# The boundary between two layers, tile by tile: order of the last output unit, the norm, the first input units and their weight splits

## Chip, core and metric

The kernel runs on one core of one Trainium2 chip: TensorE for matrix products, VectorE, ScalarE and GpSimd for the rest, SyncE for most of the DMA queue. The metric is the device time of one execution in microseconds (us).

## What is computed

One step of a two-layer decoder trunk on 256 prompt tokens and 8 sequences of 8 sample tokens (T = 320 columns), in float32. Layer 0 mixes with windowed attention and a gated recurrence, layer 1 with a short gated convolution. The change lies between the two: the output product of layer 0, the normalisation with shift and scale of layer 1, the input product of layer 1.

```python
for layer in range(DEPTH):
    mod = (cond @ ada_w[layer] + ada_b[layer])[:, None, :]
    shift, scale, gate = jnp.split(mod, 3, axis=-1)
    h = rms_norm(x, norm_w[layer]) * (1 + scale) + shift
    ...                                   # even: attention + recurrence, proj = h @ w_in, mix @ w_out
    x = x + gate * out                    # odd: u, g_in, g_out, z = split_cols(h @ w_in, ...)
```

## The kernel before

Activations lie transposed, 16 tiles (KC) of 128 features by 320 columns. A **unit** is 256 output columns of one weight: two PSUM banks (m = 0, 1), four **quarters** (q) of 512 KB, each of four k tiles. Float32 products are made of three: a weight quarter `raw` is split by ScalarE into a rounded part `wh` (`split_hi`) and by VectorE into the rest `wl` (`split_lo`), h likewise into `hh` and `hl`, and TensorE does wh*hh, wh*hl, wl*hh. There is one buffer per quarter number, so a quarter of the next unit can be split when TensorE has released the old one (`quarter_used`), and its `raw` reloaded when the split is done (`lo_ready`). Output units of layer 0 (`out0`, u = 0 to 7, number 26 + u) use pproj banks 0 and 1 or 2 and 3 in turn; the units of layer 1's input (`in1`, steps i = 0 to 7 of four units k, from number 34) the same.

Beside this runs the product cond @ ada_w in 48 **groups** of 32 small matmuls (`ada_accumulate`, line 633), 2 MB of weights each, one group per unit; `ada_accumulate_gap` takes groups 41 and 42 from buffers of their own (`adaw_gap`) between the layers.

Every engine works its list in order, and the order is written out by hand. At the boundary it is, before the change:

- TensorE: unit 33 (`unit`, lines 658 to 660), group 40, `norm_sum` (ones times the sum of squares `ssq`, line 752), groups 41 and 42, `first_units` (the first two in1 units, quarter by quarter in turn, lines 1115 to 1117), the third unit. Group 43 comes at the start of in1 step 1.
- VectorE: `residual` of the last two tiles (lines 2135 to 2139), `add_squares` (2154), mean and Newton steps in `token_norm` (1739, 1730 to 1734), then per pair of tiles `modulate` (1753 normalise, 1758 and 1760 on the sample columns) and `low_part` (1764, makes `hl`, signals `h_ready`).
- ScalarE: `x1_squares` (1512), `token_rsqrt` (1273, 1275), per pair `modulate` (1289 shift and scale of the prompt columns, 1293 makes `hh`). Quarter 3 of unit 34 is split after the second pair; the quarters of unit 35 after all pairs.
- SyncE: two gap groups behind unit 31's loads, unit 33's quarters with group 40 ahead of the last, then units 34, 35 and on; group 43 in in1 step 0.

## Time and profile before

| | us |
|---|---|
| median of 3 runs (lowest to highest) | 1331.48 (1331.09 to 1332.65) |
| the profiled execution | 1332.64 |
| its span, first to last instruction | 1331.0 |
| TensorE busy / VectorE / ScalarE / GpSimd | 1302.3 / 741.0 / 568.4 / 70.7 |
| mean granted TensorE clock, share of full | 0.994 |

The rows further down come from this profiled execution; times in them count from the start of its span. A row of a timeline gives start and duration in us, engine and source line, operation, tile written and tiles read, partitions by columns; in brackets is how long the engine stood idle before it and which instruction released it. Matmuls are pipelined, so one row's duration is longer than the distance to the next.

### The profile page before, as it was taken

How to read it: one execution, taken by the hardware profiler on the slowest of the kernel's cores; microseconds unless marked ns; L12 is line 12 of the kernel's file. 1: busy time of each engine (PE TensorE's matmuls, PEld its weight loads, DVE VectorE, ACT ScalarE, POOL GpSimd, SP SyncE). 2: the span in 40 equal slices, each digit the busy share in tenths (PEclk: the TensorE clock that was granted, in tenths of full speed). 3: DMA queues.
4: the chain of work that ended last, by engine and by line, in shares of the span. 5: the costliest groups of instructions: out<-in, count | busy, mean ns of one | idle time of the engine just before them, and what ended most of it. 6: DMA issues, size and time to landing. Idle time of an engine off the chain costs nothing.

```text
span 1331.0 us, 25444 instructions
## 1 busy us (share of the span) xinstructions
PE 1302.3 (98%) x10250; PEld 1205.1 (91%) x10250; DVE 741.0 (56%) x1462; ACT 568.4 (43%) x852; POOL 70.7 (5%) x137
## 2 busy tenths in 40 slices
PE   6899999999999999999999899999999999999999
PEld 3688898888898889899999799999999999999998
DVE  2445577665778787856444844544445355454442
ACT  3443355465646565564323633333332333333332
POOL 5000003000011111000000000000000000000000
PEclk9899999999999999999999999999999999999999
DMA  9999896465566767578796264655646444544552
GB/s 312 332 374 342 284 346 213 159 197 200 180 234 206 244 211 252 180 253 282 255 357 228 76 220 136 207 188 158 218 131 222 137 150 128 168 148 146 165 162 66
DMA packets 200932, 281.80 MB, mean 212 GB/s; under 512 B 9738, under 2 KB 164659, under 8 KB 200195
## 3 DMA queue, kind: packets, MB, share of 16 engines
q1 hardware_dynamic: 192802, 258.71, 58.3%
q0 software_dynamic: 4720, 18.89, 4.3%
q10 hardware_dynamic: 3306, 2.72, 0.7%
q8 instruction: 77, 1.26, 0.4%
q14 instruction: 27, 0.22, 0.0%
HBM read 269.66 MB, written 12.47 MB: 212 GB/s over the span
## 4 chain that ended last, share of the span: by engine, by line
PE 93%; DVE 3%; DMA 2%; ACT 1%; issue 1%; ACTq 0%; DVEq 0%
PE pproj L658 15%; PE pproj L660 15%; PE pproj L659 15%; PE pproj L676 8%; PE pproj L678 7%; PE pproj L677 7%; PE bank L633 7%; PE pproj L726 2%; PE pproj L728 2%; PE pproj L727 2%; PE pproj L770 1%; PE bank L935 1%; DMA raw<-in_even_w_in 1%; DMA acts<-in_state_conv 1%; PE bank L997 1%; PE bank L968 1%
## 5 line engine op out<-in xcount | busy, mean ns | idle before, releaser
L1663 DVE TENSOR_TENSOR wl<-raw,wh 128x1024 fp32r<-128x1024 f32 x180 | 219.6, 1225 | 276.3 <-ACT wh L1208 274.5
L658 PE MATMUL pproj<-hh,wh 128*128 128x320 f32 x1152 | 357.2, 310 | 0.0
L660 PE MATMUL pproj<-hh,wl 128*128 128x320 f32 x1152 | 356.0, 309 | 0.0
L659 PE MATMUL pproj<-hl,wh 128*128 128x320 f32 x1152 | 355.9, 309 | 0.0
L1208 ACT ACTIVATE wh<-raw 128x1024 fp32r<-128x1024 f32 x180 | 190.3, 1059 | 344.0 <-PE pproj L660 333.0
L658 PEld LDWEIGHTS pproj<-hh,wh 128*128 128x128 f32 x1152 | 216.2, 188 | 4.2 <-issue 4.1
L659 PEld LDWEIGHTS pproj<-hl,wh 128*128 128x128 f32 x1152 | 216.2, 188 | 0.0
L660 PEld LDWEIGHTS pproj<-hh,wl 128*128 128x128 f32 x1152 | 216.2, 188 | 0.0
L1227 ACT ACTIVATE wh<-raw 128x1024 fp32r<-128x1024 f32 x116 | 122.3, 1057 | 205.0 <-PE pproj L678 137.9
L676 PE MATMUL pproj<-hh,wh 128*128 128x320 f32 x640 | 205.0, 320 | 0.0
L678 PE MATMUL pproj<-hh,wl 128*128 128x320 f32 x640 | 198.2, 310 | 0.0
L677 PE MATMUL pproj<-hl,wh 128*128 128x320 f32 x640 | 198.1, 310 | 0.0
L1680 DVE TENSOR_TENSOR wl<-raw,wh 128x1024 fp32r<-128x1024 f32 x116 | 141.6, 1221 | 53.1 <-ACT wh L1227 52.7
L676 PEld LDWEIGHTS pproj<-hh,wh 128*128 128x128 f32 x640 | 120.7, 189 | 19.2 <-issue 18.2
L677 PEld LDWEIGHTS pproj<-hl,wh 128*128 128x128 f32 x640 | 120.9, 189 | 0.0
L678 PEld LDWEIGHTS pproj<-hh,wl 128*128 128x128 f32 x640 | 120.6, 188 | 0.0
L726 PE MATMUL pproj<-hh,wh 128*128 128x320 f32 x256 | 83.3, 325 | 3.9 <-DVE hl L1764 3.9
L727 PE MATMUL pproj<-hl,wh 128*128 128x320 f32 x256 | 80.3, 313 | 0.0
L728 PE MATMUL pproj<-hh,wl 128*128 128x320 f32 x256 | 80.2, 313 | 0.0
L633 PE MATMUL bank<-adaw,cond 128*32 128x256 f32 x1216 | 76.9, 389 | 0.0
L658 PE MATMUL pproj<-yh,wh 128*128 128x320 f32 x224 | 69.7, 311 | 0.0
L660 PE MATMUL pproj<-yh,wl 128*128 128x320 f32 x224 | 69.2, 309 | 0.0
(353 smaller groups left out, 1669.6 us busy)
## 6 DMA issues: line engine op xcount, KB each, us to landing
adaw<-in_ada_w SPq DMA_DIRECT2D x152, 512.0 KB, 6.8
raw<-in_odd_w_in SPq DMA_DIRECT2D x128, 512.0 KB, 3.8
raw<-in_even_w_in SPq DMA_DIRECT2D x104, 512.0 KB, 5.2
ada<-in_ada_w SPq DMA_DIRECT2D x32, 512.0 KB, 9.1
raw<-in_even_w_out SPq DMA_DIRECT2D x32, 512.0 KB, 5.8
raw<-in_odd_w_out SPq DMA_DIRECT2D x32, 512.0 KB, 3.5
s<-in_state_hgrn POOLq DMA_DIRECT2D x8, 512.0 KB, 5.1
out_sh_s<-s POOLq DMA_DIRECT2D x8, 512.0 KB, 4.4
```

Source lines behind the costliest of these rows:

```text
L633: last = mm(bank[0][32 * j:32 * j + 32, 0:UC], cond[:, k, :], buf[:, j, :], start=(k == 0), stop=(k == 15), skip_group_check=True)
L658: mm(out, wh[:, q, k, cs], oph[:, kk, :], start=(kk == 0), stop=False)
L659: mm(out, wh[:, q, k, cs], opl[:, kk, :], start=False, stop=False)
L660: last = mm(out, wl[:, q, k, cs], oph[:, kk, :], start=False, stop=(kk == KC - 1))
L676: mm(out, wh[:, n % 4, k, cs], hh[:, kk, :], start=(kk == 0), stop=False)
L677: mm(out, wh[:, n % 4, k, cs], hl[:, kk, :], start=False, stop=False)
L678: last = mm(out, wl[:, n % 4, k, cs], hh[:, kk, :], start=False, stop=(kk == KC - 1))
L726: mm(out, wh[:, n % 4, k, cs], hh[:, kk, :], start=(k == 0), stop=False)
L1208: A(wh[:, q], raw[:, q], ACT.Copy).then_inc(hi_ready, 1)
L1227: A(wh[:, n % 4], raw[:, n % 4], ACT.Copy).then_inc(hi_ready, 1)
L1663: tt(wl[:, q], raw[:, q], wh[:, q].bitcast(F32), ALU.subtract).then_inc(lo_ready, 1)
L1680: tt(wl[:, n % 4], raw[:, n % 4], wh[:, n % 4].bitcast(F32), ALU.subtract).then_inc(lo_ready, 1)
```

## The change

- SyncE loads group 43 as a third gap group, ahead of unit 33's quarters, after a wait for the last sample state's store (`hs_out`), since its buffer lies over that state. The load in in1 step 0 goes, and TensorE takes the group behind groups 41 and 42.
- The last output unit does its first tile (m = 0) through all of k, then the second; a quarter is released in the second pass.
- Residual and square of the last two tiles are done one at a time; their squares are summed by TensorE (`norm_sum_last`) into the bank of the sum instead of by VectorE. Order on TensorE: unit 33, sum, sum of tile 14, group 40, sum of tile 15, groups 41 to 43, first units.
- Splits of unit 34's quarters go between these steps; quarter 3 on VectorE stands between mean and Newton steps.
- Tiles 0 and 1 of h are made one at a time, the others in pairs with the normalising of the next pair ahead of the low part of the last.
- The first two in1 units go through k together: per tile of h both units' both banks, 12 matmuls.
- Unit 35's quarters are split between the pairs of tiles: two after pair 3, two after pair 5 on ScalarE.

```diff
-    adaw_gap = [sb(f"adaw_gap{n}", [P, 4, QK, UC], F32, o_acts + (C_Y * T + n * 4 * QK * UC) * 4) for n in range(2)]
+    adaw_gap = [sb(f"adaw_gap{n}", [P, 4, QK, UC], F32, o_acts + (C_Y * T + n * 4 * QK * UC) * 4) for n in range(3)]
...
+        def load_gap(n):
+            for s in range(4):
+                sp.dma_start(ada_dst(adaw_gap[n][:, s], 41 + n), ada_src(41 + n, s)).then_inc(s_ag[n], 16)
...
+                if 2 * i + p == 7:
+                    sp.wait_ge(hs_out, 16 * HH)
+                    load_gap(2)
...
-            for s in range(4):
-                sp.dma_start(ada_dst(adaw_gap[n][:, s], 41 + n), ada_src(41 + n, s)).then_inc(s_ag[n], 16)
+            load_gap(n)
...
-        in1(0, True)
+        in1(0, False)
...
-                pe.wait_ge(ss_done, KC)
-            mm(bank[2][:, 0:T], ones[:], ssq, start=True, stop=True).then_inc(ss_sum, 1)
+                pe.wait_ge(ss_done, KC - 2)
+            mm(bank[2][:, 0:T], ones[:], ssq, start=True, stop=(layer == 0)).then_inc(ss_sum, 1)
+        def norm_sum_last(m):
+            pe.wait_ge(m_sq, m + 1)
+            mm(bank[2][:, 0:T], ones[:], hb[:, m, :], start=False, stop=(m == 1)).then_inc(ss_sum, 1)
...
+        def last_out0():
+            U = U_OUT0 + 7
+            pe.wait_ge(bank_free[1], U // 2 + BOFF)
+            for m in range(2):
+                out = pproj[:, 2 + m, 0:T]
+                cs = slice(m * P, m * P + P)
+                for q in range(4):
+                    if m == 0:
+                        pe.wait_ge(lo_ready, 4 * U + q + 1)
+                    for k in range(QK):
+                        kk = QK * q + k
+                        mm(out, wh[:, q, k, cs], hh[:, kk, :], start=(kk == 0), stop=False)
+                        mm(out, wh[:, q, k, cs], hl[:, kk, :], start=False, stop=False)
+                        last = mm(out, wl[:, q, k, cs], hh[:, kk, :], start=False, stop=(kk == KC - 1))
+                    if m == 1:
+                        last.then_inc(quarter_used, 1)
+                    elif q == 3:
+                        last.then_inc(m_dot, 1)
...
-                if u < 7:
-                    ada_accumulate(33 + u)
+                if u == 7:
+                    last_out0()
+                    continue
+                ada_accumulate(33 + u)
...
+        norm_sum(1)
+        norm_sum_last(0)
         ada_accumulate(40)
-        norm_sum(1)
-        for n in range(2):
+        norm_sum_last(1)
+        for n in range(3):
...
-            for n, (u, q) in enumerate(FIRST_IN1):
-                pe.wait_ge(lo_ready, 4 * U_IN1 + n + 1)
-                for m in range(2):
-                    out = pproj[:, 2 * u + m, 0:T]
-                    cs = slice(m * P, m * P + P)
-                    for k in range(QK):
-                        kk = QK * q + k
-                        if m == 0 and k % 2 == 0:
-                            pe.wait_ge(h_ready, 2 * KC + kk + 2)
-                        mm(out, wh[:, n % 4, k, cs], hh[:, kk, :], start=(kk == 0), stop=False)
-                        mm(out, wh[:, n % 4, k, cs], hl[:, kk, :], start=False, stop=False)
-                        last = mm(out, wl[:, n % 4, k, cs], hh[:, kk, :], start=False, stop=(kk == KC - 1))
-                last.then_inc(quarter_used, 1)
+            for q in range(4):
+                pe.wait_ge(lo_ready, 4 * U_IN1 + 2 * q + 2)
+                for k in range(QK):
+                    kk = QK * q + k
+                    pe.wait_ge(h_ready, 2 * KC + (kk + 1 if kk < 2 else kk // 2 * 2 + 2))
+                    for u in range(2):
+                        n = 2 * q + u
+                        for m in range(2):
+                            out = pproj[:, 2 * u + m, 0:T]
+                            cs = slice(m * P, m * P + P)
+                            mm(out, wh[:, n % 4, k, cs], hh[:, kk, :], start=(kk == 0), stop=False)
+                            mm(out, wh[:, n % 4, k, cs], hl[:, kk, :], start=False, stop=False)
+                            last = mm(out, wl[:, n % 4, k, cs], hh[:, kk, :], start=False, stop=(kk == KC - 1))
+                        if k == QK - 1:
+                            last.then_inc(quarter_used, 1)
...
-            if static and i > 0:
-                ada_accumulate(42 + i, i + 33)
+            if static and i > 1:
+                ada_accumulate(42 + i, i + 32)
...
+        def modulate_tile(e):
+            sh = mods[:, 48 + e, 0:1]
+            act.wait_ge(t_nrm, e + 1)
+            A(hb[:, e, 0:SEQ], hb[:, e, 0:SEQ], ACT.Identity, bias=sh, scale=s1[:, e, 0:1]).then_inc(t_aff, 1)
+            act.wait_ge(t_hb, e + 1)
+            act.wait_ge(t_aff, e + 1)
+            A(hh[:, e, :], hb[:, e, :], ACT.Copy).then_inc(t_hi, 1)
...
-                around(U_OUT0 + u, lambda: x1_squares(u), hold=(u == 7))
+                if u == 7:
+                    for m in range(2):
+                        act.wait_ge(m_x, m + 1)
+                        A(hb[:, m, :], acts[:, C_X1 + 14 + m, :], ACT.Square).then_inc(m_sq, 1)
+                        if m == 0:
+                            for q in range(3):
+                                split_hi(U_IN1, q)
+                    continue
+                around(U_OUT0 + u, lambda: x1_squares(u))
         for i in range(1, 4):
             out0(i)
+        split_hi(U_IN1, 3)
         token_rsqrt(1)
-        for j in range(KC // 2):
+        for e in range(2):
+            modulate_tile(e)
+        for j in range(1, KC // 2):
             modulate(1, j, j % 2)
-            if j == 1:
-                split_hi(U_IN1, 3)
+            if j in (3, 5):
+                for q in (j - 3, j - 2):
+                    split_hi(U_IN1 + 1, q)
...
+            if layer:
+                split_lo(U_IN1, 3)
...
+        def second_normed(j):
+            if j >= 2:
+                dve.wait_ge(h_ready, 2 * KC + 2 * j - 2)
+            tt(hbs[j % 2], acts[:, C_X1 + 2 * j:C_X1 + 2 * j + 2, :], rstd[:, None, :].to_broadcast([P, 2, T]), ALU.mult)\
+                .then_inc(h_nrm, 1)
...
+        def second_samples(j):
+            dve.wait_ge(h_nrm, KC // 2 + j)
...
+        def seam_residual(m):
+            c = KC - 2 + m
+            g = mods[:, 32 + c, :]
+            ps, x = pproj[:, 2 + m, 0:T], acts[:, C_X1 + c, :]
+            if m == 0:
+                dve.wait_ge(m_dot, 1)
+            else:
+                dve.wait_ge(quarter_used, 4 * U_OUT0 + 32)
+            st(tt(seqs(gtmp[:, m, :]), seqs(ps[:, SEQ:T]), g[:, 1:NSEQ][:, :, None].to_broadcast([P, NB, NJ]), ALU.mult))
+            last = stt(x[:, 0:SEQ], ps[:, 0:SEQ], g[:, 0:1], x[:, 0:SEQ], ALU.mult, ALU.add)
+            if m == 1:
+                last.then_inc(bank_free[1], 1)
+            st.settle()
+            tt(x[:, SEQ:T], x[:, SEQ:T], gtmp[:, m, :], ALU.add).then_inc(m_x, 1)
+        def normed_tile(e):
+            tt(hb[:, e, :], acts[:, C_X1 + e, :], rstd, ALU.mult).then_inc(t_nrm, 1)
+        def sample_tile(e):
+            hs = seqs(hb[:, e, SEQ:T])
+            dve.wait_ge(t_nrm, e + 1)
+            st(tt(hs, hs, s1[:, e, 1:NSEQ][:, :, None].to_broadcast([P, NB, NJ]), ALU.mult))
+            st.settle()
+            tt(hs, hs, mods[:, 48 + e, 1:NSEQ][:, :, None].to_broadcast([P, NB, NJ]), ALU.add).then_inc(t_hb, 1)
+        def low_tile(e):
+            dve.wait_ge(t_hi, e + 1)
+            tt(hl[:, e, :], hb[:, e, :], hh[:, e, :].bitcast(F32), ALU.subtract).then_inc(h_ready, 1)
...
+                    seam_residual(0)
+                    for q in range(2):
+                        split_lo(U_IN1, q)
+                    seam_residual(1)
+                    split_lo(U_IN1, 2)
+                    continue
+                around(U_OUT0 + u, evac)
                 if u in (2, 6):
                     mod_out((33 + u) // 4)
         for i in range(1, 4):
             out0(i)
         token_norm(1)
-        for j in range(KC // 2):
-            if j >= 2:
-                dve.wait_ge(h_ready, 2 * KC + 2 * j - 2)
-            modulate(1, j, j % 2, C_X1)
-            if j >= 1:
-                low_part(1, j - 1, (j - 1) % 2)
-            if j == 2:
-                split_lo(U_IN1, 3)
+        normed_tile(0)
+        sample_tile(0)
+        normed_tile(1)
+        low_tile(0)
+        sample_tile(1)
+        second_normed(1)
+        low_tile(1)
+        second_samples(1)
+        for j in range(2, KC // 2):
+            second_normed(j)
+            low_part(1, j - 1, (j - 1) % 2)
+            if j in (4, 6):
+                for q in (j - 4, j - 3):
+                    split_lo(U_IN1 + 1, q)
+            second_samples(j)
...
                 if isinstance(i, int) and i == 0 and k < 2:
-                    for n in range(0 if k == 0 else 6, 6 if k == 0 else 7):
+                    for n in range(4 if k == 0 else 6, 6 if k == 0 else 7):
                         split_hi(U_IN1 + 1 + n // 4, n % 4)
...
                 if isinstance(i, int) and i == 0 and k < 2:
-                    for n in range(0 if k == 0 else 6, 6 if k == 0 else 7):
+                    for n in range(4 if k == 0 else 6, 6 if k == 0 else 7):
                         split_lo(U_IN1 + 1 + n // 4, n % 4)
```

## Rows read from the trace of the kernel before

**Rows 1.** The page, part 1: busy us, share of span, instructions

```profile
PE 1302.3 (98%) x10250; PEld 1205.1 (91%) x10250; DVE 741.0 (56%) x1462; ACT 568.4 (43%) x852; POOL 70.7 (5%) x137
```

**Rows 2.** Windows across the boundary: busy us by engine, clock, DMA share, GB/s

```profile
730.00:740.00 10.00, 6.04 (x98) 3.01 (x90) 6.84 (x17) 3.58 (x7) 0.00 (x0) 1.00 0.15 49
740.00:750.00 10.00, 7.97 (x44) 7.74 (x45) 9.61 (x18) 8.49 (x14) 0.00 (x0) 0.83 0.17 52
```

**Rows 3.** TensorE by time: start, duration, operation, idle before it

```profile
729.71 1.93 PE L633 MATMUL bank<-adaw,cond 128*32 128x256 f32 x32
733.12 0.81 PE L752 MATMUL bank<-norm,ones 128*128 128x320 f32 x2 [1.47 <-DVE norm L2154]
733.85 3.66 PE L633 MATMUL bank<-adaw_gap,cond 128*32 128x256 f32 x64
740.99 0.38 PE L1115 MATMUL pproj<-hh,wh 128*128 128x320 f32 x1 [3.48 <-DVE hl L1764]
...
743.15 0.64 PE L1115 MATMUL pproj<-hh,wh 128*128 128x320 f32 x1 [1.04 <-DVE hl L1764]
...
758.18 0.42 PE L1115 MATMUL pproj<-hh,wh 128*128 128x320 f32 x1 [0.29 <-DVE wl L1663]
758.43 0.32 PE L1116 MATMUL pproj<-hl,wh 128*128 128x320 f32 x1
...
772.36 0.31 PE L658 MATMUL pproj<-hh,wh 128*128 128x320 f32 x1
```

**Rows 4.** VectorE by time, 729 to 744

```profile
729.82 0.23 DVE L2135 TENSOR_TENSOR stmp<-pproj,mods 128x64 f32<-128x64 f32 x1 [1.14 <-PE pproj L660]
...
734.03 0.49 DVE L1739 TENSOR_SCALAR norm<-bank 128x320 f32<-128x320 f32 x1 [0.97 <-PE bank L752]
735.56 0.49 DVE L1730 TENSOR_TENSOR norm<-norm 128x320 f32<-128x320 f32 x1 [1.03 <-ACT norm L1275]
...
737.14 0.82 DVE L1753 TENSOR_TENSOR norm<-acts,norm 128x640 f32<-128x640 f32 x1
...
740.02 0.82 DVE L1764 TENSOR_TENSOR hl<-norm,hh 128x640 fp32r<-128x640 f32 x1
...
742.28 0.82 DVE L1764 TENSOR_TENSOR hl<-soft,hh 128x640 fp32r<-128x640 f32 x1
743.01 1.22 DVE L1663 TENSOR_TENSOR wl<-raw,wh 128x1024 fp32r<-128x1024 f32 x1
```

**Rows 5.** ScalarE by time, 717 to 740

```profile
717.40 1.04 ACT L1208 ACTIVATE wh<-raw 128x1024 fp32r<-128x1024 f32 x1
...
731.27 0.74 ACT L1512 ACTIVATE norm<-acts 128x640 f32<-128x640 f32 x1 [3.85 <-DVE acts L2139]
734.56 0.47 ACT L1273 ACTIVATE norm<-norm 128x320 f32<-128x320 f32 x1 [2.55 <-DVE norm L1739]
...
738.00 1.09 ACT L1289 ACTIVATE norm<-norm,mods,s 128x256 f32<-128x256 f32 x2 [2.47 <-DVE norm L1753]
739.18 0.74 ACT L1293 ACTIVATE hh<-norm 128x640 fp32r<-128x640 f32 x1
```

**Rows 6.** TensorE by time, start of layer 0's projection

```profile
46.81 0.61 PE L726 MATMUL pproj<-hh,wh 128*128 128x320 f32 x1 [3.92 <-DVE hl L1764]
...
52.97 0.37 PE L727 MATMUL pproj<-hl,wh 128*128 128x320 f32 x1
```

**Rows 7.** Window during the last output units

```profile
690.00:700.00 10.00, 10.00 (x83) 9.46 (x85) 4.52 (x7) 3.18 (x3) 0.00 (x0) 1.00 1.06 380
```

**Rows 8.** DMA issues, 700 to 720: count, size, us to landing

```profile
raw<-in_even_w_out SPq DMA_DIRECT2D x1, 512.0 KB, 7.6
```

**Rows 9.** SyncE's queue by time: quarter 3, last output unit

```profile
703.69 0.38 SPq L444 DMA_DIRECT2D raw<-in_even_w_out  x1
```

**Rows 10.** GpSimd's queue by time: last store of sample states

```profile
577.37 0.91 POOL L363 DMA_DIRECT2D out_sh_s<-s  x1 [3.68 <-DVE s L2043]
```

**Rows 11.** TensorE by time, start of the second in1 step

```profile
801.05 1.93 PE L633 MATMUL bank<-adaw,cond 128*32 128x256 f32 x32
```

More of the change, by code:

```diff
@@ L246, in hybrid_step_kernel @@
     s_xt = sem("x_transposed")
-    s_ag = [sem(f"ada_gap_landed{n}") for n in range(2)]
+    s_ag = [sem(f"ada_gap_landed{n}") for n in range(3)]
     h_nrm, h_aff = sem("h_normed"), sem("h_affine")
+    t_nrm, t_aff, t_hb, t_hi = sem("tile_normed"), sem("tile_affine"), sem("tile_samples"), sem("tile_hi")
+    m_dot, m_x, m_sq = sem("seam_tile_summed"), sem("seam_x1_written"), sem("seam_squared")
     s_cst, s_vec, s_xin, s_cin, s_scin = (sem(x) for x in ("const_landed", "vec_landed", "x_landed", "c_landed", "sc_landed"))
@@ L470, in in1 @@
                     if ada and k == 3 and q == 3:
[L471 to L474 removed]
+                        load_ada_last(i)
                     sp.wait_ge(lo_ready, 4 * U + q - 3)
                     sp.dma_start(raw[:, q], w_in1[:, QK * q:QK * q + QK, ds(k * D + i * UC, UC)]).then_inc(s_wq[q], 16)
[L477 removed]
+        in1(0, False)
         with sp.Fori(1, 5) as i:
@@ L1279, in token_rsqrt @@
             rsqrt(rstd, hb[:, 0, :]).then_inc(rs_ready, 1)
+        def modulate_tile(e):
[5 more added lines that the diff above has]
+            A(hh[:, e, :], hb[:, e, :], ACT.Copy).then_inc(t_hi, 1)
         def modulate(layer, j, par):
-            n = KC // 2 * layer + j + 1
+            n = KC // 2 * layer + j + 1 - layer
             h = hbs[par]
@@ L1736, in token_norm @@
         def token_norm(layer):
-            dve.wait_ge(ss_sum, layer + 1)
+            dve.wait_ge(ss_sum, 3 * layer + 1)
             tsc(hb[:, 0, :], bank[2][:, 0:T], 1.0 / D, EPS, ALU.mult, ALU.add).then_inc(ms_ready, 1)
+            if layer:
+                split_lo(U_IN1, 3)
             dve.wait_ge(rs_ready, layer + 1)
@@ L1747, in scales @@
                           nw[:, ds(16 * layer + j, n)][:, :, None].to_broadcast([P, n, NSEQ]), ALU.add, ALU.mult))
-        def modulate(layer, j, par, cx):
-            n = KC // 2 * layer + j + 1
-            h = hbs[par]
-            tt(h, acts[:, ds(cx + 2 * j, 2), :], rstd[:, None, :].to_broadcast([P, 2, T]), ALU.mult).then_inc(h_nrm, 1)
-            dve.wait_ge(h_nrm, n)
-            hs = h[:, :, SEQ:T].rearrange("p c (b j) -> p c b j", j=NJ)
-            s1c = s1[:, ds(2 * j, 2), 1:NSEQ][:, :, :, None].to_broadcast([P, 2, NB, NJ])
-            sh = mods[:, ds(48 * layer + 2 * j, 2), 1:NSEQ][:, :, :, None].to_broadcast([P, 2, NB, NJ])
+        def second_normed(j):
[5 more added lines that the diff above has]
+            dve.wait_ge(h_nrm, KC // 2 + j)
+            hs = hbs[j % 2][:, :, SEQ:T].rearrange("p c (b j) -> p c b j", j=NJ)
+            s1c = s1[:, 2 * j:2 * j + 2, 1:NSEQ][:, :, :, None].to_broadcast([P, 2, NB, NJ])
+            sh = mods[:, 48 + 2 * j:48 + 2 * j + 2, 1:NSEQ][:, :, :, None].to_broadcast([P, 2, NB, NJ])
             st(tt(hs, hs, s1c, ALU.mult))
@@ L1762, in low_part @@
         def low_part(layer, j, par):
-            dve.wait_ge(h_hi, (KC // 2 + 4 + HH) * layer + j + 1)
+            dve.wait_ge(h_hi, (KC // 2 + 4 + HH) * layer + j + 1 - layer)
             tt(hl[:, ds(2 * j, 2), :], hbs[par], hh[:, ds(2 * j, 2), :].bitcast(F32), ALU.subtract).then_inc(h_ready, 2)
```

5 lines of the change are left out of this document (removed).

## Prediction

> **What bounds the kernel now.** I read the page first: TensorE is busy 1302.3 us of 1331.0 [rows 1], so a change pays only where it removes TensorE work or a TensorE wait. Next the windows of 10 us across the boundary between the layers: busy time falls to 6.04 and 7.97 of 10 us, and in the second of these the granted clock is 0.83 [rows 2]; the windows before and behind are full. Then TensorE in order of time in that stretch [rows 3], and VectorE and ScalarE beside it [rows 4, 5], where the waits name their releasers.
>
> The reader should see one chain. The last output unit ends and group 40 starts at 729.71. TensorE then waits 1.47 us for the sum of squares, sums (733.12), runs two gap groups (3.66 us), waits 3.48 us for the first two tiles of h, runs six matmuls, waits 1.04 us for the next two, and then runs slowly: the window's 0.83 is a mean over the full level (2.4 GHz) and the half one (1.2 GHz). At 758.18 it waits once more, for a weight split [rows 2, 3].
>
> The account of it: from 729.71 to 772.36, where the third in1 unit begins, 42.65 us pass. A streaming matmul costs (772.36 - 758.43)/95 = 0.1466 us. The work is 1.93 (group 40) + 0.73 (sum, 733.12 to 733.85) + 3.66 + 192 x 0.1466 = 28.15, together 34.47 us. So 8.18 us are lost [rows 3], and that caps what a better order can bring, apart from work moved in or out.
>
> **The change part by part.**
>
> *Last output unit, tile by tile.* The same 96 matmuls, the first tile through all of k, then the second: no time of its own. It needs all four weight quarters in the first half. The unit starts about 729.71 - 96 x 0.1466 = 715.6 and now reaches quarter 3 at 715.6 + 36 x 0.1466 = 720.9, where it used to at 726.2. ScalarE splits that quarter at 717.40 [rows 5] and VectorE needs 1.22 us more [rows 4], about 719.8 with hand-offs: covered by 1.1 us. The quarters are released only in the second half (the first at 724.4), so the next unit's splits start later, hidden until first use past 739.
>
> *Squares on TensorE.* Out: two dependent VectorE adds, the wait of 1.47 us. In: two more sums of 0.73 each [rows 3]. Residual and square of the last tile: the residual starts at 729.82 and the square at 731.27 for two tiles [rows 4, 5]; even at that length, with 0.47 for a 320-wide ScalarE pass [rows 5], the square of one tile is ready by 731.8. But TensorE does sum, sum, group 40, then the last sum: 729.71 + 2 x 0.73 + 1.93 = 733.10, against 733.12 before. Behind that wait stand the gap groups and the first units; it costs nothing, and it gains nothing either, since group 40 is now what is late. The two sums back to back may cost less; bounds 0 to 0.4 us gained.
>
> *Weight split in the norm chain.* From the mean (734.03) to the first normalised tile (737.14) is 3.11 us [rows 4]. VectorE now puts the split of quarter 3 (1.22) behind the 0.49 mean: 1.71, where the next step waited 1.53 (735.56 - 734.03) [rows 4]. It delays by 0.1 to 0.2. So normalising starts at 734.01 + 3.11 + 0.1 = 737.2, as before.
>
> *First two tiles singly.* Before, 737.14 to 740.99: 3.85 us [rows 3, 4]. No row has this chain with one tile, so by halves: normalise 0.49 (the 320-wide row at 734.03) + 0.04; affine 1.09/2 + 0.09; copy 0.47 + 0.10; low part 0.49 + 0.15; hand-offs are the gaps between the pair's rows [rows 4, 5]. Sum 2.38, so tile 0 is ready at 739.6. Bounds: 1.9 (half of 3.85) and 3.85.
>
> *Third gap group.* TensorE goes from 733.10 over 0.73 and 1.5 x 3.66 to 739.3. So the 3.48 us wait becomes about 0.3. The group's work in the second in1 step goes: 1.93 long at 801.05 [rows 11], 1.83 to 1.93 by the rows, I take 1.87. That is a full gain, since TensorE has no gap there.
>
> *First units through k together.* 12 matmuls per tile of h, 1.76 us, 3.52 a pair. VectorE and ScalarE make a pair in 742.28 - 740.02 = 2.26 us [rows 4], so after the start TensorE is the slower side. The exception is tiles 2 and 3: VectorE works off 4 x 0.49 + 4 x 0.3 (64-wide steps, 0.23 and a hand-off) + 2 x 0.32 + 3 x 0.82 = 6.3 us, plus 0.3 of waits and hand-off, so they come at 737.2 + 6.6 = 743.8; TensorE asks at 739.6 + 3.52 = 743.1. Stall 0.7, bounds 0 to 1.3.
>
> *Splits of the later quarters between the tiles.* Two pairs carry two splits: 2.26 + 2 x 1.22 = 4.7 us against 3.52 used, 1.2 over; each pair without gives back 1.26. Followed through, the smallest lead is about 1 us (tiles 8 and 12). ScalarE now waits inside the stream for a released quarter, with the last four tiles queued behind; that release comes a full quarter (7 us) before those tiles are used. The wait at 758.18 goes.
>
> *End of the first units.* 739.6 + 28.15 + 0.7 = 768.45. The two units now end 6 matmuls (0.88 us) apart, not 24. ScalarE must copy the first unit's bank out (640 wide, 0.74 as at 739.18 [rows 5]) before the third unit may write it; that cover is nearly gone, and I take 0.2 us. So 768.65 against 772.36: 3.7 us. With 1.87: **5.6 us**. Check: 8.18 - 1.46 for the two extra sums leaves 6.72 at most for everything; 5.6 loses 1.2 of it to waits (0.3 + 0.7 + 0.2).
>
> *SyncE queue.* Four 512 KB loads move ahead of unit 33's weights, out of the in1 loop. They wait for the last state store, issued at 577.37 [rows 10], over 100 us earlier: free. Behind them stand unit 33's four loads, group 40 and the next units'. The queue is saturated there, 1.06 busy at 380 GB/s [rows 7]: 2.1 MB cost 5.5 us. Quarter 3 was issued at 703.69 [rows 9] and took 7.6 [rows 8], landing 711.3, now 716.8. It must land by 720.9 - 1.06 - 1.22 - 0.2 = 718.4. Cost nothing, with 1.6 us to spare.
>
> **The sum.** The profiled execution is 1332.64 us with a span of 1331.0; the median is 1331.48, 1.16 lower. 1332.64 - 5.6 = 1327.0 there, and **1325.8 us** for the median. Own range: 1324.4 (no waits, cheaper sums) to 1327.3 (stalls at their upper bounds).
>
> **The rivals.**
>
> *The clock falls at the start of the first units.* After a wait of 3.92 us at 46.81 TensorE took 6.16 us for 22 matmuls [rows 6] that cost 3.23 at full clock: 2.93 lost. For it: the first units again come straight behind the sums and the gap groups, as when it fell. Against it: the groups stood in the window with clock 1.00 [rows 2], the half level came behind waits of 3.48 and 1.04 [rows 3], and no wait above 0.7 is left. With it: 1328.7. The new loop also changes PSUM bank every 3 matmuls instead of every 12. The stretch from 758.43 to 772.36 holds seven bank changes and still makes 0.1466 us a matmul [rows 3]. The Trainium skill, page "TensorE: Matmul & The Clock Gate", section "A second HAM failure mode: psum-queue depth-cycling", says that a kernel that cycles through PSUM banks can pause between groups and swing between the clocks. By that rule this loop would lose what the rival prices; the trace, with no loss over its bank changes, does not bear it out so far.
>
> *The moved loads are late.* If the backlog they cause were twice my 5.5 us, quarter 3 would land at 722.3, 3.9 us too late: 1329.7. Against it: the queue runs near its measured rate.
>
> *The tiles bring no earlier start.* If handling single tiles costs as much as the pair and the stalls come back elsewhere, only the moved group is left: 1331.48 - 1.87 = 1329.6. For it: on both engines a half-width instruction costs over half (0.49 to 0.82, 0.47 to 0.74 [rows 4, 5]).
>
> *Slower: VectorE and ScalarE become the bound of the first units.* Each now waits for the other several times per pair, with splits in between. If every one of the seven pairs took what I reckon for two, 4.7 us, they would need 32.9 us where TensorE needs 24.6: 8.3 lost, 1334.1. It beats the gain from 4.3 us a pair. Against it: pairs of 2.26, five of seven without splits.
>
> **How the numbers follow.** Forecast 0.71, clock 0.10 (0.03 of it through bank changes), late loads 0.07, no earlier start 0.07, slower 0.05. The range 1324.0 to 1329.0 takes in the first two, 0.81. About 0.2% (2.7 us) can be told from no change: faster is below 1328.8, the forecast and most of the clock case, 0.79; within, 0.15; slower, 0.06.
>
> **What would show it.** Right: no wait above 0.7 us between the last output unit and the third in1 unit, clock 1.00 throughout, the first in1 matmul near 739.6, the third unit near 768.6, no 32-column group in the second in1 step. Squares: the last sum begins straight behind group 40, not behind a square. Wrong: a wait for a split inside the last output unit (late loads), matmuls 0.27 us apart at the start of the first units (clock), waits for the low part of h at every pair (the slower case).

## Result and profile after

| | before | after |
|---|---|---|
| median of 6 runs each, us (lowest to highest) | 1331.28 (1330.08 to 1334.39) | 1323.64 (1322.53 to 1326.87) |
| ratio, 95% interval | | 0.9944 (0.9934 to 0.9954) |
| the profiled execution / its span | 1332.64 / 1331.0 | 1325.19 / 1323.5 |
| mean granted TensorE clock | 0.994 | 0.998 |

The change makes the kernel faster by 7.6 us between the medians. The forecast was 1325.8 in a range from 1324.0: it named the right direction and place, and the measured time lies 0.36 us below its range.

The page of after, part 1, answers [rows 1]. The windows across the boundary answer [rows 2]; their columns are the stretch, its length, busy us (instructions) of TensorE, its weight loads, VectorE, ScalarE and GpSimd, then the granted clock, DMA share and GB/s.

```profile
PE 1299.3 (98%) x10254; PEld 1202.0 (91%) x10254; DVE 739.3 (56%) x1465; ACT 568.7 (43%) x854; POOL 70.8 (5%) x137
...
730.00:740.00 10.00, 9.81 (x143) 6.10 (x136) 7.66 (x18) 5.02 (x10) 0.00 (x0) 1.00 0.48 149
740.00:750.00 10.00, 9.83 (x68) 9.57 (x67) 9.16 (x15) 7.98 (x13) 0.00 (x0) 1.00 0.10 26
```

The two windows that held 6.04 and 7.97 us of TensorE work [rows 2] now hold 9.81 and 9.83, and the second has the clock at 1.00 where it had 0.83. TensorE in order of time, after (start, duration, line, operation, idle before it and its releaser), answers [rows 3] and [rows 11]:

```profile
728.68 0.70 PE L758 MATMUL bank<-norm,ones 128*128 128x320 f32 x2
729.21 0.70 PE L763 MATMUL bank<-norm,ones 128*128 128x320 f32 x2
729.84 1.93 PE L639 MATMUL bank<-adaw,cond 128*32 128x256 f32 x32
731.71 0.81 PE L763 MATMUL bank<-norm,ones 128*128 128x320 f32 x2
732.44 5.39 PE L639 MATMUL bank<-adaw_gap,cond 128*32 128x256 f32 x96
738.02 0.39 PE L1151 MATMUL pproj<-hh,wh 128*128 128x320 f32 x1 [0.19 <-DVE hl L2290]
...
741.95 0.41 PE L1151 MATMUL pproj<-hh,wh 128*128 128x320 f32 x1 [0.17 <-DVE hl L1828]
...
766.54 0.31 PE L1153 MATMUL pproj<-hh,wl 128*128 128x320 f32 x1
766.77 0.41 PE L664 MATMUL pproj<-hh,wh 128*128 128x320 f32 x1
...
795.36 0.27 PE L1172 MATMUL bank<-ident,cst 128*16 128x128 f32 x1
795.39 0.39 PE L664 MATMUL pproj<-hh,wh 128*128 128x320 f32 x1
```

The reader should see a list almost without brackets. The waits of 1.47, 3.48 and 1.04 us are gone; 0.19 and 0.17 are left. The stretch from the end of the last output unit to the third in1 unit is 766.77 - 728.68 = 38.09 us, against 42.65. At the second in1 step no group of 32 columns stands any more: its first matmul follows the transposes at once.

VectorE of after, same stretch, answers [rows 4]:

```profile
732.55 0.49 DVE L1797 TENSOR_SCALAR norm<-bank 128x320 f32<-128x320 f32 x1 [1.79 <-PE bank L763]
732.96 1.22 DVE L1721 TENSOR_TENSOR wl<-raw,wh 128x1024 fp32r<-128x1024 f32 x1
...
735.67 0.49 DVE L2277 TENSOR_TENSOR norm<-acts,norm 128x320 f32<-128x320 f32 x1
...
737.39 0.49 DVE L2290 TENSOR_TENSOR hl<-norm,hh 128x320 fp32r<-128x320 f32 x1 [0.31 <-ACT hh L1325]
```

The mean follows the last sum, a weight split hides behind it, and the first tile alone takes from 735.67 to 738.02 (TensorE's first matmul on it), 2.35 us, where the first pair took 3.85 [rows 3, 4].

One measure serves for all runs below. **A** is the time from the start of the span to the end of the last output unit (the start of the first operation behind it); **B** from there to the first matmul of the second in1 step, so that it holds the whole boundary and group 43 wherever it runs; **C** is the rest. (Most of the expectations call that step the third; it is the same one, i = 1.) For before, with 729.71 [rows 3] and the first matmul behind group 43 [rows 11], and for after:

```profile
802.92 0.41 PE L658 MATMUL pproj<-hh,wh 128*128 128x320 f32 x1
```

| | A | B | C | span |
|---|---|---|---|---|
| before | 729.71 | 73.21 | 528.1 | 1331.0 |
| after | 728.68 | 66.71 | 528.1 | 1323.5 |

The boundary gives 6.50 us. The other 1.03 lie ahead of it, where the same is computed: there the change moves one group's load, puts the last output unit's matmuls in another order and starts on its first tile's residual beside them.

### The profile page after: what moved, and what is told of

The parts are those of the page before. It is cut to its first block, busy times and chain, and to the rows that moved or that the text cites. A ratio compares the mean times of both kernels' runs of the same rounds, so it can differ in the third digit from the quotient of the medians.

```text
span 1323.5 us, 25447 instructions
## 1 busy us (share of the span) xinstructions
PE 1299.3 (98%) x10254; PEld 1202.0 (91%) x10254; DVE 739.3 (56%) x1465; ACT 568.7 (43%) x854; POOL 70.8 (5%) x137
## 4 chain that ended last, share of the span: by engine, by line
PE 95%; DMA 2%; DVE 2%; ACT 1%; ACTq 0%; issue 0%; DVEq 0%
PE pproj L664 15%; PE pproj L665 15%; PE pproj L666 15%; PE pproj L682 8%; PE pproj L684 7%; PE pproj L683 7%; PE bank L639 7%; PE pproj L732 2%; PE pproj L733 2%; PE pproj L734 2%; PE pproj L781 1%; PE bank L946 1%; DMA raw<-in_even_w_in 1%; DMA acts<-in_state_conv 1%; PE pproj L1151 1%; PE bank L1008 1%
## 5 line engine op out<-in xcount | busy, mean ns | idle before, releaser
L664 PE MATMUL pproj<-hh,wh 128*128 128x320 f32 x1120 | 347.4, 310 | 0.0
L666 PE MATMUL pproj<-hh,wl 128*128 128x320 f32 x1120 | 346.1, 309 | 0.0
L665 PE MATMUL pproj<-hl,wh 128*128 128x320 f32 x1120 | 346.1, 309 | 0.0
L664 PEld LDWEIGHTS pproj<-hh,wh 128*128 128x128 f32 x1120 | 210.2, 188 | 3.9 <-issue 3.7
L665 PEld LDWEIGHTS pproj<-hl,wh 128*128 128x128 f32 x1120 | 210.2, 188 | 0.0
L666 PEld LDWEIGHTS pproj<-hh,wl 128*128 128x128 f32 x1120 | 210.2, 188 | 0.0
L682 PE MATMUL pproj<-hh,wh 128*128 128x320 f32 x640 | 204.3, 319 | 0.0
L684 PE MATMUL pproj<-hh,wl 128*128 128x320 f32 x640 | 197.7, 309 | 0.0
L683 PE MATMUL pproj<-hl,wh 128*128 128x320 f32 x640 | 197.6, 309 | 0.0
L682 PEld LDWEIGHTS pproj<-hh,wh 128*128 128x128 f32 x640 | 120.1, 188 | 19.2 <-issue 18.2
L683 PEld LDWEIGHTS pproj<-hl,wh 128*128 128x128 f32 x640 | 120.3, 188 | 0.0
L684 PEld LDWEIGHTS pproj<-hh,wl 128*128 128x128 f32 x640 | 120.1, 188 | 0.0
L732 PE MATMUL pproj<-hh,wh 128*128 128x320 f32 x256 | 82.6, 323 | 3.9 <-DVE hl L1828 3.9
L733 PE MATMUL pproj<-hl,wh 128*128 128x320 f32 x256 | 79.7, 311 | 0.0
L734 PE MATMUL pproj<-hh,wl 128*128 128x320 f32 x256 | 79.7, 311 | 0.0
```

Of the source, the lines that this page charges most:

```text
L664: mm(out, wh[:, q, k, cs], oph[:, kk, :], start=(kk == 0), stop=False)
L665: mm(out, wh[:, q, k, cs], opl[:, kk, :], start=False, stop=False)
L666: last = mm(out, wl[:, q, k, cs], oph[:, kk, :], start=False, stop=(kk == KC - 1))
L682: mm(out, wh[:, n % 4, k, cs], hh[:, kk, :], start=(kk == 0), stop=False)
L683: mm(out, wh[:, n % 4, k, cs], hl[:, kk, :], start=False, stop=False)
L684: last = mm(out, wl[:, n % 4, k, cs], hh[:, kk, :], start=False, stop=(kk == KC - 1))
```

## Experiments

### Is the time ahead of the boundary part of the change?

The changed kernel once more, without an edit:

> The changed kernel again, to size its gain and what varies around it. The stretch between the layers is measured as B: from the end of the last output unit on TensorE to the first matmul of in1 step 1. B was 73.2 us before (729.71 to 802.92) and 66.7 in the first trace of the changed kernel (728.68 to 795.39): 6.5 us. Theory A (the change acts in B alone; the rest of the first difference of 7.6 us is half-clock stretches that come and go in code that is the same): B is 66.7 +- 0.2 again, the ratio comes nearer to 0.9951, and the granted clock outside B differs from the first trace. Theory B (the change also helps outside of this stretch): the ratio stays at 0.9944 or below and the same 1 us is again gained ahead of the last output unit.

Measured: 1325.74 us (1323.98 to 1325.92), ratio 0.9951 (0.9937 to 0.9965). A 729.25, B 66.70, C 528.1. Theory A holds: the ratio is nearer to 0.9951, B is the same, and the clock ahead of it differs (below).

The kernel before once more, without an edit:

> The kernel before once more, for a second trace of it. Theory A (the part of the span ahead of the boundary varies between executions whatever the kernel, and the boundary itself does not): the end of the last output unit lies anywhere from 726 to 730 us, the distance from it to the third in1 step is 73.2 us within 0.5, the rest behind it 528.1 us. Rival B (the changed kernel is also faster outside the boundary): the end lies at 729.7 us again, and above that of the changed kernel (728.7 and 729.3).

Measured: one execution of 1330.27 us, span 1328.7; A 727.34, B 73.19, C 528.2. Its waits on TensorE, from 700 to 810 us (what waited for what, us in total, times, longest), repeat those of [rows 3], and the second window again has the lower clock:

```profile
PE pproj L1115 <- DVE hl L1764: 4.5, 2, 3.5
PE bank L752 <- DVE norm L2154: 1.5, 1, 1.5
PE pproj L1115 <- DVE wl L1663: 0.2, 1, 0.2
...
740.00:750.00 10.00, 9.23 (x54) 9.23 (x55) 9.62 (x18) 8.17 (x15) 0.00 (x0) 0.83 0.16 52
```

What follows: B is fixed by the kernel to 0.02 us (two pairs of traces), C is the same to 0.1 in all, and A varies with the execution. Over the twelve traces of this study A runs from 726.18 to 729.81 us, and the two of before, 729.71 and 727.34, lie within that. Most of it comes in the first 50 us, where TensorE waits for a first load. That wait on TensorE in the trace with A 726.38 (squares added on VectorE, below) and in the one with A 729.52 (last unit plain, below):

```profile
PE bank L766 <- DMA acts<-in_hgrn_norm_w: 6.4, 1, 6.4
```

```profile
PE bank L766 <- DMA acts<-in_hgrn_norm_w: 9.4, 1, 9.4
```

The waits differ by 3.0 and the A by 3.1. Over the twelve traces this wait is 6.3 to 9.4 us. A second part is the clock right behind it: from 40 to 62 us the mean granted clock is 0.92 in eight traces and 0.84 in four (before, the changed kernel once more, two gap groups, last unit and additions as before). A less the wait is 719.2 to 720.6 in the eight, one trace of before among them, and 720.8 to 722.0 in the four. The profiled execution of before had in addition a stretch at the half clock near 213 us, which no other trace had:

```profile
205.00:215.00 10.00, 7.84 (x45) 7.58 (x43) 6.32 (x11) 6.93 (x10) 3.31 (x7) 0.83 0.45 146
```

Against the trace of after it the same instructions on VectorE lose 1.0 us by 223 us and 0.6 more by 239, and nothing from there to the boundary; without these 1.6 it would stand at 720.4 in that comparison. So no effect of the change on A shows; one of some tenths of a us can't be excluded.

### The sums: where the squares are added, and what group 40 does

Squares added on VectorE again, tile by tile; the tile order of the last unit stays:

```diff
-        norm_sum(1)
-        norm_sum_last(0)
         ada_accumulate(40)
-        norm_sum_last(1)
+        norm_sum(1)
...
+        def seam_add(m):
+            dve.wait_ge(m_sq, m + 1)
+            dve.wait_ge(ss_done, KC - 2 + m)
+            tt(ssq, ssq, hb[:, m, :], ALU.add).then_inc(ss_done, 1)
...
                     seam_residual(0)
+                    seam_add(0)
...
                     seam_residual(1)
+                    seam_add(1)
```

> Undoes one part: the last two squares are added by VectorE again, one tile at a time, and TensorE does group 40, then one sum. Theory A (in the changed kernel the last sum waits behind two sums and group 40, so the squares on TensorE gain nothing and cost two sums): the mean starts 0.9 us earlier relative to the last output unit, first in1 matmul 8.4 us behind that unit's end instead of 9.3, B 65.8, about 1322.7 against 1323.6. Theory B (the sums on TensorE are worth the 1.0 us of VectorE adds that they replace): B grows by 0.5 to 1.0, 1324.4.

Measured: 1323.92 us (1321.86 to 1325.4), ratio 0.9944 (0.993 to 0.9957); A 726.38, B 65.77. TensorE, and VectorE's last addition:

```profile
726.38 1.93 PE L639 MATMUL bank<-adaw,cond 128*32 128x256 f32 x32
...
727.77 0.49 DVE L2277 TENSOR_TENSOR norm<-norm 128x320 f32<-128x320 f32 x1 [0.54 <-ACT norm L1613]
...
728.31 0.81 PE L758 MATMUL bank<-norm,ones 128*128 128x320 f32 x2
729.05 5.39 PE L639 MATMUL bank<-adaw_gap,cond 128*32 128x256 f32 x96
734.78 0.39 PE L1149 MATMUL pproj<-hh,wh 128*128 128x320 f32 x1 [0.34 <-DVE hl L2294]
```

The sum starts straight behind group 40, without a wait, although both additions are back on VectorE: the last one starts at 727.77, is 0.49 long and ready by the time the group ends. The boundary is 0.94 us shorter than in the changed kernel, as theory A had it. So the two added sums are TensorE time on the path (0.53 and 0.63 us by the starts of the rows of after), and the wait of 1.47 us [rows 3] could be ended without them.

Group 40 behind the last sum:

```diff
-        ada_accumulate(40)
         norm_sum_last(1)
+        ada_accumulate(40)
```

> Moves one thing: group 40 from ahead of the last sum to behind it. Theory A (TensorE's own work and the norm chain end within 0.2 us of each other at the first units, so a faster chain alone gains only the two waits that are left): mean 1.5 us earlier, tile 0 ready 1.5 us earlier, but the first in1 matmul only 0.2 us away from where it was, the wait at the third tile (0.33) gone, B 66.5 to 66.7. Theory B (the chain alone sets the start): first in1 matmul 1.5 us earlier, B 65.2, 1322.1.

Measured: 1323.52 us (1322.62 to 1325.04), ratio 0.9939 (0.9924 to 0.9954); A 728.42, B 66.24. TensorE, and VectorE's low part of the first tile:

```profile
729.92 0.81 PE L763 MATMUL bank<-norm,ones 128*128 128x320 f32 x2 [0.26 <-ACT norm L1615]
730.66 1.93 PE L639 MATMUL bank<-adaw,cond 128*32 128x256 f32 x32
...
735.60 0.49 DVE L2290 TENSOR_TENSOR hl<-norm,hh 128x320 fp32r<-128x320 f32 x1 [0.31 <-ACT hh L1325]
...
737.70 0.41 PE L1151 MATMUL pproj<-hh,wh 128*128 128x320 f32 x1
```

The last sum starts 1.50 us behind the unit in place of 3.03, and the first tile of h is ready by 736.1, but TensorE comes to it only at 737.70: it has its own list to work off. Of 1.5 us on VectorE and ScalarE 0.47 arrive: the first matmul comes 9.28 us behind the unit for 9.34, and the stall of 0.41 at tiles 2 and 3 goes. That is theory A, with a B 0.3 below its 66.5 to 66.7. At this point TensorE's work bounds the boundary, and only work taken from it helps.

The last output unit by quarter, as before the change; both squares go to TensorE behind group 40, and on VectorE and ScalarE the first three splits of unit 34 stand ahead of the last residuals and squares:

```diff
-                if u == 7:
-                    last_out0()
-                    continue
-                ada_accumulate(33 + u)
+                if u < 7:
+                    ada_accumulate(33 + u)
...
         norm_sum(1)
-        norm_sum_last(0)
         ada_accumulate(40)
+        norm_sum_last(0)
         norm_sum_last(1)
```

> The last output unit goes quarter by quarter with both of its tiles done at its end, as before the change; its two squares still go to TensorE as terms of the sum, and both stand behind group 40. Theory A (prediction: the tile order and the sums on TensorE bring nothing, because group 40 and the sums' own time on TensorE are what is late): the last sum starts 2.9 to 3.2 us behind the unit's end where the changed kernel has 3.03, and the distance from that end to the third in1 step is 66.6 to 66.9 us (changed kernel 66.71). Rival B (the tile order is worth what its earlier residual saves on VectorE): both residuals, 0.6 us each, and both squares, 0.47 us each, stand between the unit's end and the last sum: last sum 0.5 to 1.0 us later, distance 67.2 to 67.7 us.

Measured: 1323.44 us (1322.44 to 1325.95), ratio 0.9945 (0.9928 to 0.9961); A 729.52, B 66.71, to the hundredth that of the changed kernel, as theory A had it.

```profile
729.52 0.70 PE L758 MATMUL bank<-norm,ones 128*128 128x320 f32 x2
730.15 1.93 PE L639 MATMUL bank<-adaw,cond 128*32 128x256 f32 x32
732.01 1.34 PE L763 MATMUL bank<-norm,ones 128*128 128x320 f32 x4
733.29 5.39 PE L639 MATMUL bank<-adaw_gap,cond 128*32 128x256 f32 x96
```

No wait at 732.01: both squares are ready when group 40 ends. With squares on TensorE the tile order is worth nothing.

Both as before the change, each tile still with its own instructions (the splits as in the last run):

```diff
-                if u == 7:
-                    last_out0()
-                    continue
-                ada_accumulate(33 + u)
+                if u < 7:
+                    ada_accumulate(33 + u)
...
-        norm_sum(1)
-        norm_sum_last(0)
         ada_accumulate(40)
-        norm_sum_last(1)
+        norm_sum(1)
...
+                    seam_residual(0)
                     seam_residual(1)
+                    seam_add(0)
+                    seam_add(1)
```

> The last output unit goes quarter by quarter and its two squares are added on VectorE, both as before the change (group 40, then one sum); the other parts of the change stay. With the changed kernel, the one with VectorE's additions alone and the one with the plain unit alone it fills a square of two by two. Theory A (the tile order pays only where TensorE is free to take the sum early): TensorE waits about 1.5 us for the sum behind group 40, as in the kernel before; the sum starts 3.4 us behind the unit's end, the first matmul of in1 9.9 us behind it, and the distance from that end to the third in1 step is 67.2 us. So the tile order is worth 1.4 us with additions on VectorE and nothing with squares on TensorE. Rival B (the additions on VectorE are better whatever the tile order): 66.2 us or less.

Measured: 1325.8 us (1323.73 to 1326.92), ratio 0.9962 (0.9949 to 0.9974); A 729.81, B 66.28.

```profile
732.41 0.81 PE L758 MATMUL bank<-norm,ones 128*128 128x320 f32 x2 [0.66 <-DVE norm L2271]
```

My expectation missed: the wait is 0.66, not 1.5, because residual, square and addition, split into two tiles each, run beside each other on the two engines; the 3.4 us came from before, where the square was one instruction over both tiles [rows 5]. The square of two by two, as B:

| | squares on TensorE | added on VectorE |
|---|---|---|
| last unit tile by tile | 66.71 (the change) | 65.77 |
| last unit by quarter | 66.71 | 66.28 |

The squares on TensorE cost 0.43 to 0.94 us; the tile order pays 0.51, and only with the additions on VectorE. Neither theory's figure is met (67.2, or 66.2 and less), but what rival B claims, that the additions are the better whatever the tile order, holds in both rows.

### The third gap group

Group 43 goes back to the second in1 step, with its load in the first:

```diff
-        in1(0, False)
+        in1(0, True)
...
-        for n in range(3):
+        for n in range(2):
             ada_accumulate_gap(n)
```

> Undoes one part: group 43 goes back to in1 step 1, TensorE has two gap groups. Theory A (the chain of norm and first tile sets the start of the first units, the third group lies in its shadow): first in1 matmul at the same distance from the last output unit, 9.3 us, TensorE idle there 2.0 instead of 0.2, B 1.9 us longer, 1325.5. Theory B (TensorE's work sets the start): the first units start up to 1.8 earlier and B stays within 0.2. If the wait of 2 us lets the clock fall, 1.7 more.

Measured: 1327.58 us (1326.77 to 1328.66), ratio 0.9972 (0.996 to 0.9984); A 727.66, B 69.85. TensorE's first matmul of in1, the two windows (clock in the third column from the right) and the group in its old place:

```profile
737.01 0.39 PE L1151 MATMUL pproj<-hh,wh 128*128 128x320 f32 x1 [1.92 <-DVE hl L2290]
...
730.00:740.00 10.00, 8.08 (x96) 5.49 (x89) 7.57 (x17) 4.92 (x11) 0.00 (x0) 0.89 0.38 117
740.00:750.00 10.00, 10.00 (x66) 10.00 (x66) 8.63 (x15) 7.46 (x12) 0.00 (x0) 0.94 0.13 40
...
795.64 1.93 PE L639 MATMUL bank<-adaw,cond 128*32 128x256 f32 x32
```

The first matmul stands 9.35 us behind the unit, as in the changed kernel (9.34): the group filled a wait, theory A. Of the 3.14 us that B loses, 2.04 lie behind the third in1 unit, where the group stands again (30.66 us to the second step's first matmul, for 28.62). The third unit itself comes 39.19 us behind the output unit instead of 38.09: that 1.10 is the clock, which falls to its half level around 738 to 741, less the stall of 0.4 at tiles 2 and 3 that goes.

### The first two tiles singly

```diff
-        for e in range(2):
-            modulate_tile(e)
-        for j in range(1, KC // 2):
+        for j in range(KC // 2):
...
-        normed_tile(0)
-        sample_tile(0)
-        normed_tile(1)
-        low_tile(0)
-        sample_tile(1)
+        second_normed(0)
+        second_samples(0)
         second_normed(1)
-        low_tile(1)
+        low_part(1, 0, 0)
```

> The first two tiles are normalised, modulated, copied and subtracted as one pair (two tiles in each instruction), as before the change; all else as in the changed kernel. Theory A: the first matmul of in1 starts 1.5 us later behind the last output unit (10.8 us in place of 9.3; VectorE's first low part takes 0.82 us and the affine 0.74 us where the single ones take 0.49 and 0.60 us), the stalls at the next tiles shrink by 0.2 to 0.5 us, and the distance from the end of the last output unit to the third in1 step's first matmul is 67.7 to 68.2 us where the changed kernel has 66.71. Rival B (single tiles bring nothing, since the second pair sets the pace): 66.7 us, the first matmul later and the stalls gone by the same 1.5 us.

Measured: 1325.24 us (1323.65 to 1326.34), ratio 0.9959 (0.9945 to 0.9973); A 727.06, B 67.77.

```profile
737.90 0.38 PE L1151 MATMUL pproj<-hh,wh 128*128 128x320 f32 x1 [1.69 <-DVE hl L1826]
...
730.00:740.00 10.00, 8.31 (x116) 5.44 (x113) 8.04 (x15) 5.44 (x10) 0.00 (x0) 1.00 0.35 108
740.00:750.00 10.00, 10.00 (x70) 10.00 (x69) 8.44 (x14) 7.30 (x12) 0.00 (x0) 1.00 0.19 59
```

Theory A holds: the first matmul comes 10.84 us behind the unit, 1.50 later, and 1.06 of it stays, since the stall that follows goes. Single tiles bring 1.06 us. A wait of 1.69 behind three gap groups left the clock at 1.00 here; one of 1.92 behind two, in the run above, did not.

### The order of k in the first two units

```diff
+            for n, (u, q) in enumerate(FIRST_IN1):
+                pe.wait_ge(lo_ready, 4 * U_IN1 + n + 1)
+                for m in range(2):
...
-            for q in range(4):
-                pe.wait_ge(lo_ready, 4 * U_IN1 + 2 * q + 2)
-                for k in range(QK):
```

> The first two units go through k in the order of before (quarter 0 of unit 35, quarter 0 of unit 36, then their next quarters), all else as in the changed kernel. Theory A (the tiles bound the boundary, so the order of k matters only through its stalls): in the changed kernel pairs of tiles come every 2.24 us and 12 matmuls take 1.76 us, so both orders use up the tiles at the same mean rate, but here the first quarter's two tiles feed 12 matmuls before unit 36 is touched: first matmul at the same 9.3 us behind the last output unit, each wait at tiles 2 to 4 up to 0.7 us, end of the two units 0 to 0.7 us later, and the distance from the end of the last output unit to the first matmul of the third in1 step 66.7 to 67.4 us. Rival B (the order together is what lets the changed kernel gain): 1.3 us or more later, 68.0 us or above. Rival C: the clock falls at the longer waits, and a half-clock stretch of 3.41 us adds 1.2 to 1.7 us on top.

Measured: 1328.34 us (1326.11 to 1331.22), ratio 0.998 (0.9968 to 0.9993); A 726.18, B 70.53.

```profile
735.53 0.38 PE L1150 MATMUL pproj<-hh,wh 128*128 128x320 f32 x1 [0.20 <-DVE hl L2288]
...
736.97 0.41 PE L1150 MATMUL pproj<-hh,wh 128*128 128x320 f32 x1 [0.76 <-DVE hl L2288]
...
739.46 0.63 PE L1150 MATMUL pproj<-hh,wh 128*128 128x320 f32 x1 [1.78 <-DVE hl L1826]
739.89 0.47 PE L1151 MATMUL pproj<-hl,wh 128*128 128x320 f32 x1
740.15 0.47 PE L1152 MATMUL pproj<-hh,wl 128*128 128x320 f32 x1
...
742.67 0.31 PE L1150 MATMUL pproj<-hh,wh 128*128 128x320 f32 x1
```

(The two units that the expectation calls 35 and 36 are the first two, 34 and 35.) Theory A falls, and both rivals hold: in this order TensorE asks for a new tile of the first four every 3 matmuls, 0.44 us, where the changed one asks every 12, 1.76 us. From 735.53 to 739.46 it runs 6 matmuls, 0.88 us of work: 3.05 lost. Behind it, to 742.67, 12 matmuls take 3.21 us instead of 1.76, nearly all at the half level (0.27 us apart): 1.45 more. The changed kernel loses 0.60 in the first units, so of B's 3.82 us about 2.4 are waits and 1.4 the clock.

### Splits between the tiles

```diff
-            if j in (3, 5):
-                for q in (j - 3, j - 2):
-                    split_hi(U_IN1 + 1, q)
...
-                    for n in range(4 if k == 0 else 6, 6 if k == 0 else 7):
+                    for n in range(0 if k == 0 else 6, 6 if k == 0 else 7):
```

and the same for `split_lo` on VectorE.

> The splits of unit 35's first four quarters stand behind all tiles on ScalarE and VectorE, and no longer between them; all else as in the changed kernel. Theory A (the splits between the tiles cost nothing because TensorE has a lead over them by then, and are needed soon after the last tile): the tiles from 4 on come 2.2 to 4.5 us earlier and TensorE never waits for them, but the unit behind the first two waits for its first split: a wait of 0 to 1.5 us there (the tiles end at 754.6 in place of 759.3, four splits on VectorE take 4.7 us, the unit starts at 766.8), so the distance from the end of the last output unit to the third in1 step stays at 66.7 us, up to 67.5. Rival B (TensorE runs on what the splits free): matmuls wait at tile 8, about 5.4 us, and the distance is 72 us.

Measured: 1331.56 us (1330.07 to 1333.48), ratio 1.0007 (0.9998 to 1.0017); A 726.87, B 73.98. The first two units' matmul that waits, its window, and the splits on VectorE:

```profile
755.96 0.64 PE L1151 MATMUL pproj<-hh,wh 128*128 128x320 f32 x1 [4.99 <-DVE wl L1718]
...
750.00:760.00 10.00, 5.01 (x22) 4.75 (x21) 7.08 (x10) 5.95 (x8) 0.00 (x0) 0.68 0.38 121
...
753.54 4.63 DVE L1718 TENSOR_TENSOR wl<-raw,wh 128x1024 fp32r<-128x1024 f32 x4
```

Rival B holds: a wait of 4.99 at tile 8. My theory A misread the code: the splits numbered as unit 35 are quarters 2 and 3 of both first units, which take tiles 8 to 15, not those of a unit behind. The wait and a clock of 0.68 in its window cost B 7.27 us, all that the change had gained (6.50) and more: without this part the others together gain nothing.

## Why the prediction was right and where it missed

**The mechanism held.** No wait above 0.19 us was left, the clock stayed at 1.00, the last sum began straight behind group 40, and no group stood in the second in1 step, as the prediction said these would look. All four rivals fell. The clock rival: both windows have 1.00. The Trainium skill, page "TensorE: Matmul & The Clock Gate", section "A second HAM failure mode: psum-queue depth-cycling", tells of a kernel that cycles through PSUM banks, idles briefly between groups and swings between the clocks. This trace does not show that in a loop that changes its bank every three matmuls: from 741.95 to 766.77 the 168 matmuls take 24.82 us, 0.1477 each against 0.1466 in the row of before. Late loads: quarter 3 of the last output unit was issued at 704.71 and took 11.8 us, so it landed 12.2 us ahead of that unit's end where it had landed 18.4 ahead [rows 3, 8, 9]; that is 6.2 later, for the 5.5 reckoned, and nothing in the unit waits. No earlier start: the single tiles brought 1.06 us. VectorE and ScalarE as the bound: pairs come 2.24 us apart without splits and 4.64 with two, near the 2.26 and 4.7 reckoned, as the low parts of four pairs on VectorE show:

```profile
741.07 0.83 DVE L1828 TENSOR_TENSOR hl<-soft,hh 128x640 fp32r<-128x640 f32 x1 [0.40 <-ACT hh L1339]
...
743.30 0.83 DVE L1828 TENSOR_TENSOR hl<-norm,hh 128x640 fp32r<-128x640 f32 x1
...
745.54 0.82 DVE L1828 TENSOR_TENSOR hl<-soft,hh 128x640 fp32r<-128x640 f32 x1
...
750.18 0.83 DVE L1828 TENSOR_TENSOR hl<-norm,hh 128x640 fp32r<-128x640 f32 x1
```

**Inside the boundary every size was a little too high.** Predicted was a gain of 5.6, measured one of 6.50:

| step | predicted, us | after, us |
|---|---|---|
| unit's end to last sum | 3.39 | 3.03 |
| last sum to first in1 matmul | 6.5 | 6.31 |
| from there to the third unit | 29.05 | 28.75 |
| group 43 out of the second in1 step | -1.87 | -1.94 |

The first row is the sums: I took 0.73 each, the distance from the one sum of before to the group behind it [rows 3]; in the stream they take 0.53 and 0.63, and group 40 1.87 for 1.93. The bounds "0 to 0.4 us gained" held this, and I took their zero end. The sentence "it gains nothing either" was right about the tile order with squares on TensorE (66.71 in both) and too kind about the squares: against additions on VectorE they lose 0.43 to 0.94. The second row is the norm chain (3.96 for 4.1) and the single tile (2.35 for 2.38); halves of the pair's rows were good to 0.03. In the third row the stall at tiles 2 and 3 is 0.41 where 0.7 stood, since they come 6.3 us behind the start of the normalising, not 6.6, and everything behind it, the bank copy included, 0.19 where I had 0.2. Together 0.92.

**The steps that failed are the size of the boundary's gain and the lower end of the range.** The prediction's sum took 5.6 us (5.58 unrounded) for the boundary, and 6.50 were measured. Two of its terms make most of the 0.92: the sums at 0.73 each, group 40 included (0.36 us), and the stall of 0.7 (0.29 us). With the boundary sized rightly the forecast would have been 1331.48 - 6.50 = 1325.0, inside the range. The other 1.3 us of the miss are not in the boundary; by the traces, where behind it nothing differs, they belong to the scatter of A. The range took in bounds of costs and one rival, but no term for how executions differ ahead of the boundary, and reached only 1.8 us below the forecast, though the prediction itself put what can be told from no change at 2.7. A scattered by 3.6 us over the traces here; the three runs of before, between 1331.09 and 1332.65, gave no sign of so much. Either part of the miss alone, 0.9 or 1.3 us, would have left the time inside the range.

On which side of 1324.0 the median fell was chance, by these runs. The first six runs of the changed kernel had 1323.64, five more 1325.74, all eleven together 1324.66; the last-unit variant with the same B had 1323.44. Against the runs of before that go with each set these are 7.6, 5.7 and (the variant) 7.5 us less, around the 6.50 of B. Between the two profiled executions the difference can be followed: 6.50 in B, 1.03 in A.

**What each part is worth,** taken out alone, in B: splits between tiles 7.27, order of k 3.82, third group 3.14, single tiles 1.06, tile order 0.00, squares on TensorE minus 0.94. They add up to 14.4, not to 6.50. A wait that one part leaves also drops the clock; without that the first four are about 5.1, 2.4, 2.0 and 1.1, still 9.7 with the squares. The rest is that each part is measured with the others in place, and they need one another.

The version with the additions on VectorE is the shortest at the boundary (65.77) and takes 0.9944 (0.993 to 0.9957) of the time of before. Against the changed kernel its 0.94 us are shown in the trace; its median lies among those of the changed kernel, so the time of whole executions does not tell them apart.

## What to carry to other kernels

Work moved onto an engine because it stands in a wait is a gain only while the wait is there. The change moved squares to TensorE to end a wait of 1.47 us; with the last two tiles done one at a time that wait is 0.66 without the squares on TensorE, and none with the tile order, and the squares' own time is then what is late. When a boundary is closed, close it wholly: a wait of 1.92 us left in it cost a fall of the clock beside the wait, though one of 1.69 did not. And compare traces from one event to another around the change, not from the start of the span: B repeats to 0.02 us where A scatters by 3.6, and so does the time.

## What the runs showed of the hardware

Short waits inside a busy stretch can cost a fall of TensorE's clock, and waits of nearly the same length can differ in it. Behind a wait of 1.69 us the clock stayed at 1.00, with three gap groups ahead of it; behind one of 1.92 it fell, with two. Behind 0.20, 0.76 and 1.78 in a row it fell as well, and behind 4.99 the window had 0.68. What decides was not tried: the runs with 1.69 and 1.92 differ in the groups ahead too. And a wait for a first load that is 3.0 us longer in one execution than in another left the last output unit 3.1 us later 700 us on: in this pair nothing between gave it back.
